# The first modulation of a two-network kernel moved from TensorE to VectorE, with a new order of the first loads

**Profiler page.** One profiled execution on the slowest core, in us unless ns is written; L12 is line 12 of the kernel. 1 busy time (PEld: TensorE's weight loads), 2 busy tenths in 40 slices (PEclk: granted clock), 3 DMA queues, 4 the chain that ended last, 5 costly groups with the idle time before them and its releaser, 6 DMA issues.

```text
span 2087.8 us, 36951 instructions
## 1 busy us (share of the span) xinstructions
PE 2054.4 (98%) x14244; PEld 1888.9 (90%) x14244; DVE 1512.1 (72%) x2161; ACT 985.8 (47%) x1501; POOL 390.8 (19%) x284
## 2 busy tenths in 40 slices
PE   8999999999999999999999999999999999999998
PEld 8899999999999999999877888988888998899998
DVE  5886989987767899978988524898533376866554
ACT  3444456545445566653245533432233255756453
POOL 0330203310501213324101002120020021122020
PEclk8999999999999999999999999999999999999999
DMA  7776767786676666573554322366532254664552
GB/s 280 283 264 205 261 229 259 235 302 218 210 242 207 209 203 215 197 240 131 185 171 142 111 82 98 119 201 221 195 111 91 71 182 151 218 217 163 188 186 102
DMA packets 109595, 396.38 MB, mean 190 GB/s; under 512 B 12408, under 2 KB 13056, under 8 KB 109056
## 3 DMA queue, kind: packets, MB, share of 16 engines
q1 hardware_dynamic: 108160, 389.99, 54.8%
q0 software_dynamic: 1280, 4.20, 0.6%
HBM read 393.09 MB, written 1.05 MB: 189 GB/s over the span
## 4 chain that ended last, share of the span: by engine, by line
PE 81%; DVE 15%; DMA 1%; ACT 1%; issue 1%; POOL 0%; DVEq 0%; SPq 0%; ACTq 0%; POOLq 0%
PE bank L499 20%; PE bank L500 19%; PE bank L501 19%; DVE w_lo L1450 7%; DVE stage L1471 2%; PE bank L598 2%; PE bank L599 2%; PE bank L600 2%; PE bank L671 1%; PE bank L674 1%; DVE conv L1745 1%; DVE conv L1750 1%; DVE rstd L1468 1%; PE bank L522 1%; PE bank L523 1%
## 5 line engine op out<-in xcount | busy, mean ns | idle before, releaser
L1450 DVE TENSOR_TENSOR w_lo<-stage,w_hi 128x1024 fp32r<-128x1024 f32 x536 | 714.2, 1349 | 418.6 <-ACT w_hi L1017 417.9
L1017 ACT ACTIVATE w_hi<-stage 128x1024 fp32r<-128x1024 f32 x536 | 565.1, 1059 | 830.6 <-PE bank L501 539.9
L499 PE MATMUL bank<-h_hi,w_hi 128*128 128x256 f32 (+1 forms) x2560 | 781.5, 305 | 10.8 <-DVE w_lo L1450 7.7
L500 PE MATMUL bank<-h_lo,w_hi 128*128 128x256 f32 (+1 forms) x2560 | 775.3, 303 | 0.0
L501 PE MATMUL bank<-h_hi,w_lo 128*128 128x256 f32 (+1 forms) x2560 | 775.3, 303 | 0.0
L499 PEld LDWEIGHTS bank<-h_hi,w_hi 128*128 128x128 f32 x2560 | 483.5, 189 | 41.5 <-DVE w_lo L1450 11.9
L501 PEld LDWEIGHTS bank<-h_hi,w_lo 128*128 128x128 f32 x2560 | 483.4, 189 | 21.5
L500 PEld LDWEIGHTS bank<-h_lo,w_hi 128*128 128x128 f32 x2560 | 481.1, 188 | 21.8 <-issue 0.5
L1471 DVE SCALAR_TENSOR_TENSOR stage<-stage,cvec 128x1024 f32<-128x1024 f32 x188 | 255.8, 1362 | 5.2 <-DMA stage<-in_stream 3.0
L501 PE MATMUL bank<-f_hi,w_lo 128*128 128x256 f32 (+1 forms) x448 | 146.9, 328 | 0.0
L500 PE MATMUL bank<-f_lo,w_hi 128*128 128x256 f32 (+1 forms) x448 | 146.9, 328 | 0.0
(11 more groups left out here) (254 smaller groups left out, 3254.1 us busy)
## 6 DMA issues: line engine op xcount, KB each, us to landing
stage<-in_stream SPq DMA_DIRECT2D x728, 512.0 KB, 4.3
bias<-in_bias POOLq DMA_DIRECT2D x16, 256.0 KB, 3.4
X<-in_x SPq DMA_DIRECT2D x2, 1024.0 KB, 7.0
cvec<-in_cvec SPq DMA_DIRECT2D x3, 512.0 KB, 4.1
decay<-in_decay SPq DMA_DIRECT2D x1, 1024.0 KB, 5.5
out<-X SPq DMA_DIRECT2D x4, 256.0 KB, 2.1
rope<-in_rope SPq DMA_DIRECT2D x2, 256.0 KB, 4.7
wsgu<-in_wsgu SPq DMA_DIRECT2D x2, 256.0 KB
```

The costliest lines, as they stand in the source:

```text
L499: mm(out, w_hi[:, slot, w], xh[:, c, 0:T], start=first, stop=False)
L500: mm(out, w_hi[:, slot, w], xl[:, c, 0:T], start=False, stop=False)
L1017: A(w_hi[:, m % NR, :], stage[:, n % NS, :], ACT.Copy).then_inc(hi_ready, 1)
L1450: do(V.tensor_tensor(w_lo[:, m % NR, :], stage[:, n % NS, :], w_hi[:, m % NR, :].bitcast(F32), ALU.subtract), unit_done, done_value(n))
```

**Timings so far.**

| what | value |
|---|---|
| time, median of 3 runs (lowest to highest) | 2092.4 us (2091.48 to 2095.18) |
| the profiled execution: its time, its span | 2089.62 us, 2087.8 us |
| TensorE busy, share of the span | 2054.4 us, 98% |
| VectorE busy | 1512.1 us, 72% |
| ScalarE busy | 985.8 us, 47% |
| GpSimd busy | 390.8 us, 19% |
| chain of work that ended last | PE 81%, DVE 15%, DMA 1%, ACT 1%, issue 1% |
| `stage` loads | 728 of 512 KB, 4.3 us from issue to landing (median) |

**Task.**

```python
D_MODEL, SEQ = 1024, 256

def rmsnorm(x, g):
    y = x * lax.rsqrt(jnp.mean(x * x, axis=-1, keepdims=True) + EPS)
    return y * g

def first_block(x, c, norm1_g, norm2_g, ada_w, ada_b, w_in, ...):
    c_act = jax.nn.silu(c)
    for l in range(DEPTH):
        mod = (c_act @ ada_w[l] + ada_b[l])[:, None, :]
        sh1, sc1, g1, sh2, sc2, g2 = jnp.split(mod, N_MOD, axis=-1)
        h = rmsnorm(x, norm1_g[l]) * (1.0 + sc1) + sh1
        x = x + g1 * token_mix(h, w_in[l], w_fourier[l], w_ret[l], w_out[l])
        ...

def token_mix(h, w_in, w_fourier, w_ret, w_out):
    proj = h @ w_in
    ...
```

**Change tried.** The four first units get the same layout as all other modulation units and are multiplied and summed by VectorE as they land. The TensorE matmuls on them, `ccol` and its semaphores go. `x` is loaded in two halves ahead of the units; of `cols` the first 64 columns are loaded behind the first unit and the rest behind the fifth. TensorE runs 26 filler products behind the sums of the norm. In each pair VectorE takes the first weight unit between the scaled chunks and their low parts, and ScalarE makes the high part of that unit ahead of the pair's `h_hi`.

```diff
-PRO = 4
+EARLY = 64
 def done_value(n):
-    return n + 1 - PRO
+    return n + 1
...
         def _(sp):
-            sp.dma_start(ccol[:, :], t["ccol"]).then_inc(s["ccol_in"], 16)
             sp.dma_start(cvec[:, 0, :], t["cvec"][0]).then_inc(s["c_in"], 16)
-            sp.dma_start(X[:, 0, :, :], t["x"][:, 0, :, :]).then_inc(s["x_loaded"], 16)
-            for n in range(PRO):
+            for half in range(2):
+                at = slice(half * DC // 2, (half + 1) * DC // 2)
+                sp.dma_start(X[:, 0, at, :], t["x"][:, 0, at, :]).then_inc(s["x_rest" if half else "x_loaded"], 16)
+            for n in range(NS):
                 sp.dma_start(stage[:, n, :], t["stream"][n]).then_inc(arrived[n], 16)
-            sp.dma_start(cols[:, :], t["cols"]).then_inc(s["loaded"], 16)
-            for n in range(PRO, NS):
-                sp.dma_start(stage[:, n, :], t["stream"][n]).then_inc(arrived[n], 16)
+                if n == 0:
+                    sp.dma_start(cols[:, 0:EARLY], t["cols"][:, 0:EARLY]).then_inc(s["early"], 16)
+            sp.dma_start(cols[:, EARLY:NCOL], t["cols"][:, EARLY:NCOL]).then_inc(s["loaded"], 16)
...
             for n in range(FIRST * NS):
-                if n < PRO - 1:
-                    sp.wait_ge(s["pro_used"], n + 1)
-                elif n == PRO - 1:
-                    wait_filled(sp, PLAN.step["pro"][2])
-                else:
-                    sp.wait_ge(unit_done, done_value(n))
+                sp.wait_ge(unit_done, done_value(n))
...
             fill_gap(0, "in", 14)
-            bank = open_group(PLAN.step["pro"][2])
-            pe.wait_ge(s["ccol_ready"], 1)
-
-            def first_modulation(n):
-                pe.wait_ge(arrived[n], 16)
-                for k in range(DC):
-                    last = mm(bank[:, n:n + 1], stage[:, n, k * P:(k + 1) * P], ccol[:, k:k + 1],
-                              start=(n, k) == (0, 0), stop=k == DC - 1, skip_group_check=True)
-                return last
             norm_sums(0, "n1")
-            for n in range(PRO - 1):
-                first_modulation(n).then_inc(s["pro_used"], 1)
-            close_group(first_modulation(PRO - 1), PLAN.step["pro"][2])
+            fill_gap(0, "in", 26)
...
                 for c in range(DC):
-                    if c in (2, 4, 6):
-                        first_units(4)
+                    if c % KC == 0:
+                        first_units(3 if c else 0)
+                        first_units(1)
                     act.wait_ge(s["t_ready"], c + 1)
                     A(h_hi[0][:, c, 0:S], tt[:, c % 4, 0:S], ACT.Identity, bias=MOD[:, 0, 0, c:c + 1]).then_inc(s["hhi_ready"], 1)
-                first_units(4)
+                first_units(3)
...
                 for c in range(0, DC, KC):
                     if c == 0:
-                        invert(0, "n1")
-                        first_modulations()
-                    else:
-                        for i in range(2 * KC):
-                            stream_unit()
+                        dve.wait_ge(s["early"], 16)
+                        dve.wait_ge(s["x_loaded"], 16)
+                        dve.wait_ge(s["x_rest"], 16)
+                    for i in range(2 * KC):
+                        if (c, i) == (0, 2):
+                            invert(0, "n1")
+                        stream_unit()
                     settle()
                     for k in range(KC):
                         scaled(0, "n1", c + k)
+                    stream_unit()
                     for k in range(KC):
                         rest(0, "n1", c + k)
-                    for _ in range(4):
+                    for _ in range(3):
                         stream_unit()
```

More of the change, by code:

```diff
@@ L132, in __init__ @@
         self.index, self.free_at = [], []
-        unit = partial = 0
-        group = 1
-        self.step["pro"] = (0, 0, 0, 1)
+        unit = partial = group = 0
         for layer, name, units, groups in steps:
@@ L226, in program @@
         half_sum = sb("half_sum", [P, 4])
-        ccol = sb("ccol", [P, DC])
         vsum = sb("vsum", [P, 2, 2, 2])
@@ L335, in program @@
         s = {n: sem(n) for n in (
-            "loaded", "idle", "y_added", "x_loaded", "ctx_loaded", "c_in", "ccol_in", "pro_used", "ccol_ready", "dftg_in", "rope1_in", "dfts_in", "decay_in", "loaded2", "small2", "bias_in",
+            "loaded", "idle", "y_added", "x_loaded", "ctx_loaded", "c_in", "early", "x_rest", "dftg_in", "rope1_in", "dfts_in", "decay_in", "loaded2", "small2", "bias_in",
             "c_ready", "const_ready", "sq_ready", "sq_used", "sq_added",
@@ L1104, in _ @@
             A(idle[0:1, 15:16], ones[0:1, 0:1], ACT.Silu).then_inc(s["idle"], 1)
-            act.wait_ge(s["ccol_in"], 16)
-            A(ccol[:, :], ccol[:, :], ACT.Silu).then_inc(s["ccol_ready"], 1)
             act.wait_ge(s["c_in"], 16)
             A(cvec[:, 0, :], cvec[:, 0, :], ACT.Silu).then_inc(s["c_ready"], 1)
-            act.wait_ge(s["x_loaded"], 16)
             for L in range(2):
                 if L == 0:
-                    first_norm(lambda c: None)
+                    first_norm(lambda c: act.wait_ge(s["x_loaded" if c < DC // 2 else "x_rest"], 16))
                     act.wait_ge(s["loaded"], 16)
@@ L1568, in final_norm @@
                 advance(1)
[L1570 to L1579, removed]
             def prologue():
@@ L1644, in _ @@
                     prologue()
+                    dve.wait_ge(s["loaded"], 16)
                     advance(NR)
@@ L2188, in unit_of @@
         w = inputs["ada_w"][layer] if layer < 2 else inputs["w_mod_2"][layer - 2]
-        if layer == 0 and q in (0, 1, DC, DC + 1):
-            return w[:, P * q:P * (q + 1)].reshape(DC, P, P).transpose(1, 0, 2)
         return w[:, P * q:P * (q + 1)].T
@@ L2310, in layouts @@
     cvec = np.stack([np.broadcast_to(a[name].reshape(1, D), (P, D)) for name in ("c", "c_2", "c_ctx_2")])
-    out = dict(stream=stream, cols=cols, ccol=np.ascontiguousarray(to_columns(a["c"])), cvec=np.ascontiguousarray(cvec),
+    out = dict(stream=stream, cols=cols, cvec=np.ascontiguousarray(cvec),
                x=np.ascontiguousarray(both.T.reshape(DC, P, 2, S).transpose(1, 2, 0, 3)),
```

**Predicted.** The prediction took VectorE to pace the four pairs, near 13 us each against TensorE's about 11. Gains of 7 plus 1.5 to 2 us, some 8.5 to 9 off 2092.4, gave 2083.5 us, range 2080.5 to 2087.5.

**After the run.** The edit hardly moved the run time (-0.46%).

| | before | after |
|---|---|---|
| time, median of 20 runs each | 2092.66 us | 2083.43 us |
| lowest to highest | 2085.95 to 2096.95 us | 2074.38 to 2089.11 us |
| ratio after / before, 95% interval | | 0.9954 (0.9944 to 0.9963) |
| the profiled execution: time, span | 2089.62 us, 2087.8 us | 2089.11 us, 2087.3 us |
| chain that ended last, PE and DVE | 81%, 15% | 83%, 12% |

The change takes 9.2 us off the median; the interval of the ratio stands for 7.7 to 11.7 us. The profiled execution after the change is the slowest of its twenty: its span is only 0.5 us shorter than that of before. So two questions stand: where the 9.2 us come from, and where this one execution lost them again.

The account below looks back on a forecast made before the run.

Parts of the forecast that it names:

- two terms, 7 and 1.5 to 2 us: Summands of the forecast gain: 7 us from earlier scaled chunks, 1.5 to 2 us added to reach 8.5 to 9 us.
- The start: First modulation: VectorE's four units replace TensorE's 11.27 us, so scaled chunks come near 16.2 us instead of 23.4, 7 us earlier.
- The order of a pair: Four pairs: a weight unit between scaled chunks and low parts hides about half a microsecond each, 1 to 2 us over four.
- The filler adds little: Gap before the input products: filler keeps TensorE busy where its clock had fallen, but VectorE paces the pairs; little gain.
- strongest way to the other side: Pairs: loads can't follow, each stretches 2 us and more, ending at 2094 or 2097 us; slower by over 0.2%: 0.02.
- what the prologue gains should stay gained to the end: After the prologue: TensorE is busy without a gap from 66 us (12.99 of 13 us), so the head start should last.

**Why the prediction was right, and which step was not.**

**The measured cause.** The kernel became 9.2 us faster at the median (2092.66 to 2083.43 us) because VectorE starts pacing the four pairs of the input product earlier and waits less in each. The end of the prologue (ScalarE's first high part of a weight unit behind the products that follow the input product) came at 77.79 us instead of 87.10, 9.31 us earlier. With the old order in each pair put back into the changed kernel (the chunks' low parts ahead of all four weight units) it came at 80.01 us: 7.1 us are the earlier sums with the new order of the loads, which no run separated, and 2.2 to 2.6 us the order in the pairs. In time, on one chip, the whole change gave 9.3 us (2090.58 to 2081.25), without the new order in the pairs 5.4 us, and that order alone on the kernel before 2.75 us.

**The number, and luck in it.** The prediction said 2083.5 us and the median is 2083.43. So close a hit is luck: its two terms, 7 and 1.5 to 2 us, measured 7.1 and 2.2 to 2.6 us, the interval of the gain is 7.7 to 11.7 us, and in twelve later runs the same kernel had a median of 2081.25 us.

**The start: 7 us earlier.** The prediction put the first pair's scaled chunks at 16.2 us instead of 23.4. They came at 16.70. Its own terms, the reciprocal at 12.24 us for 1.75 us and two sums of 1.22 us behind it, already add up to 16.4 us. Two errors cancelled on the way. VectorE began at 9.59 us and not near 8, released by the 64 small columns that are loaded behind the first unit. And the reciprocal's input was ready at 11.3 us (ScalarE's root began at 10.82 us instead of 11.73), so what held the reciprocal until 12.29 us was no longer its input but the two late sums ahead of it.

**The order of a pair: 1 to 2 us, under-sized.** It measured 2.2 to 2.6 us. The prediction allowed half a microsecond of waiting for each pair, 1 to 2 us over four; the two waits that the old order has in each pair are 0.18 and 0.46 us, 2.6 us in sum, and the range ended below what came.

**The filler adds little.** The prediction let the filler products keep TensorE's clock up and gave that almost no worth, since VectorE paces the pairs. Right: with the 26 filler products left out, TensorE idled 7.57 us ahead of its first product and began at half clock (granted clock 0.50 in 17 to 23 us), and the end of the prologue stayed at 77.70 us. Even with them the clock fell: after a pause of 2.18 us the mean of 17 to 23 us was 0.72. And in the kernel before it had fallen at 14.1 us, in the midst of the one-column products, and not in the gap behind them. The Trainium skill, "TensorE: Matmul & The Clock Gate", Part 1, says that the throttled clock is the default and that activity releases it. By that rule the filler would matter if TensorE set the pace; the trace agrees on the clock and shows that VectorE set it.

**The loads can follow.** The prediction's strongest way to the other side was that the loads lag and the pairs stretch by 2 us and more. The lag is there but small: in the third and fourth pair VectorE waited 0.51 and 0.42 us for the high part of a unit that came late (DMA share 0.96 and 0.98), and the pairs still went from about 13 to 12 us.

**The step that failed: "what the prologue gains should stay gained to the end", argued from TensorE being busy without a gap from 66 us on.** At the median it stayed, 9.2 us of 9.3. But the row that it was read from ends at 79 us. Between 100 and 2070 us TensorE was idle for 16.0 us in the trace before and 16.1 in the first one after, mostly in waits for VectorE of up to 2.5 us. Nor is a busy TensorE one of fixed pace. In the profiled execution 8.8 of the 9.3 us were gone at the end. Its 256-column products ran at 117 ns from start to start in 300 to 350 us, where the execution before ran them at 113, both at full clock. Over the whole trace some 7700 of them ran at the slow spacing against 5800 before, about 4.5 ns more for each: by this estimate some 8.5 us. A wait of 2.46 us for VectorE that ended at 266.9 us, with the clock at half for 3.4 us behind it, stood in this execution and not in the one before (a third profile of the kernel before had one of 2.29 us there). A second profile of the same changed kernel ended 10.6 us earlier than the first; three profiles of the kernel before spread over 9.6 us. The gain is that of the medians, and a comparison of one profile with one other would have shown 0.5 us. What sets the spacing of a stretch, and whether the change moves the odds of it, is open; in 300 to 350 us all five profiles with the change or a part of it were slow, and two of three of the kernel before were fast.

**What to carry to other kernels.**

Give work that waits for nothing but a load to the engine that is idle while it lands: here four sums of 1.22 us on VectorE replaced 11.27 us of one-column matmuls, for which VectorE stood still for 8.92 us. Inside a loop that one engine paces, put an independent operation where that engine waits for another's short answer; 0.64 us in each of four pairs came to over 2 us. Judge a small gain at the start by a mark right behind it as well as by many timed runs: here the mark repeated within 0.4 us, while whole executions of one kernel spread over 15 us.

**What the runs showed that was not expected.**

- Products of 256 columns with a weight load each run at one of two spacings at granted clock 1.00: 439 to 444 or 424 to 427 starts in 50 us, some 113 or 117 ns. A stretch can keep one of them for a hundred microseconds and more, and the same stretch of the same program has the one or the other by execution. Counted from start to start, all eight profiles have products at both. What chooses is open.
- Short stretches at half clock in the midst of a busy kernel stood at the end of waits. Between 100 and 1040 us the eight profiles have ten of 3.4 us; each begins at most 0.6 us before and 1.4 us behind the end of a wait of TensorE for VectorE of 1.9 to 2.8 us. Not every such wait is followed by one: the kernel before waited 2.22 us at 888 us, and the clock stayed full. Near 1050 to 1062 us all eight have another, of 3.4 to 10.2 us, in a run of small products in which TensorE is shown busy.
- The 64 one-column products of the kernel before run at two paces: 20 in 2 us at full clock, and 32 in 6.8 us at half. TensorE was shown busy without a pause while the clock fell, and when it fell differed by 1.9 us between the first trace of the kernel before and that with the new order in the pairs, 14.1 against 16.0 us, which moved the first pair's scaled chunks by as much.
